# Gate and up of the feed-forward as seven products for two token groups, direct products for the third

### What does this kernel compute?

```python
D_MODEL, SEQ, DEC_SEQ = 1024, 128, 1024          # 128 context tokens and 1024 latent tokens
D_FF = 2816

def swiglu(h, w_in, w_out):
    gate, up = jnp.split(h @ w_in, 2, axis=-1)   # w_in: 1024 x 5632
    return (jax.nn.silu(gate) * up) @ w_out      # w_out: 2816 x 1024

def layer_forward(x, cond, p, h0):
    sh1, sc1, g1, sh2, sc2, g2 = modulation(cond, p['mod_w'], p['mod_b'])
    h = rms_norm(x, p['mix_pre_g']) * (1.0 + sc1) + sh1
    ...                                          # layer 0: recurrent mixer, layer 1: pooling mixer
    x = x + g1 * rms_norm(y, p['mix_post_g'])
    h = rms_norm(x, p['ffn_pre_g']) * (1.0 + sc2) + sh2
    x = x + g2 * rms_norm(swiglu(h, p['ffn_w_in'], p['ffn_w_out']), p['ffn_post_g'])
    return x, state
```

### What was edited?

The two token groups of 384 latent tokens (the second and the third) are multiplied together with gate and up in a 2 x 2 scheme of seven products (Strassen's in Winograd's form). The 2 x 2 blocks are: of the weights, gate and up by first and second half of the contraction; of the activations, the two groups by first and second half of the contraction. One product of the scheme has 4 contraction tiles, so per 128 hidden features the two groups take 7 x 4 x 3 = 84 matmuls of 384 columns where the direct form has 2 x 2 x 8 x 3 = 96. The down products stay direct. The first group (which holds the context tokens) keeps direct products.

What comes with it:

- Each layer now takes all 11 blocks for the first group and then all 11 blocks for the two others, instead of the mixed order. Every block's weights are thus loaded and split twice per layer (44 blocks in all; before there were 46 block loads).
- Weights go through a ring of six slots of 128x512. Of the seven weight factors four are sums (S1 to S4), made by GpSimd from the raw blocks; three are raw blocks. ScalarE makes the high part, GpSimd the low part of five and VectorE of two.
- The four sums of the activations (T1 to T4) are made and split once per layer.
- Seven additions on VectorE per 128 hidden features put the seven results together from PSUM into SBUF; ScalarE copies the first one.
- Gate and up of 128 features come in two loads of 512 KB with rows of 512 bytes, where a 1 MB load of gate or of up alone had rows of 1 KB. Modulation weights (layer 0 from tile 20 on, all of layer 1) come in quarters of 256 KB on ScalarE's queue.
- In layer 0 the first group has 392 columns and the third 376 (products padded to 384) from the out-projection on.
- All rows of the norms are now spread by one matmul with ones. The special end of the last group is gone: both groups of the pair end in the last block, one after the other, and each is turned and stored in the same way.

```diff
-STEPS = [[(0, (0, 1)), (0, (2,))] + together(range(1, NB - TURN)) + snake(list(range(NB - TURN, NB))),
-         snake(list(range(TURN_BACK))) + together(range(TURN_BACK, NB - TAIL)) + snake(list(range(NB - TAIL, NB)))]
+RING, SEG = 6, 512
+STEPS = ([(0, b, (0,)) for b in range(NB)] + [(0, b, PAIRED) for b in range(NB)]
+         + [(1, b, (0,)) for b in range(NB)] + [(1, b, PAIRED) for b in range(NB)])
...
+A11, S1, A12, S2, S4, S3, A22 = range(7)
+B11, T1, B21, T2, B22, T3, T4 = range(7)
+SUMS = (S1, S2, S4, S3)
+HELD_AFTER = 0
...
+def on_dve(seg):
+
+    kind = seg[0][0]
+    if kind == "gu":
+        return seg[1] in ((A11, S3) if is_pair(seg) else (3,))
+    if kind == "down":
+        return len(STEPS[seg[0][1]][2]) == 1 and seg[1] == 3
+    return False
...
+def slot_free(seg):
+
+    q = SEGS[seg]
+    return SEG_LAST[SEG_LIST[q - RING]] if q >= RING else ("wout", NG - 1, 2 * (q // 2) + 3)
...
+FACTOR_BANKS = ((0, 1, 2, 3, 4, 5, 2), (0, 1, 3, 4, 5, 2, 3))
+PAIR_OUT_BANKS = (0, 1, 4, 5, 2, 3)
...
+                if item[0] == "gu":
+                    layer, b = STEPS[item[1]][:2]
+                    for up in range(2):
+                        c0 = up * DFF + (HB * b + item[2]) * P
+                        sp.dma_start(raw[:, s, up * GC // 2:(up + 1) * GC // 2].rearrange("p (k n) -> p k n", k=KT),
+                                     a[f"l{layer}_ffn_w_in"][:, c0:c0 + P].rearrange("(k p) n -> p k n", p=P)
+                                     ).then_inc(raw_landed[s], 16)
...
+            def ffn_factor(key):
+
+                s, j, i = key[1:]
+                layer, seg = STEPS[s][0], segments_of(key)[0]
+                bank_free(key)
+                if s == STEP_OF[layer, 1][0] and j == 0:
+                    pe.wait_ge(combo_lo, combos(layer, i, COMBO_PARTS - 1))
+                pe.wait_ge(*seg_ready(seg))
+                product(bank[BANK[key]][:, 0:GT], lambda k: weights(seg, k), lambda k: factor(i, k), range(4)
+                        ).then_inc(done, 1)
...
+            def factor_sums():
+                for u in PAIR_UNITS:
+                    s, j = u
+                    for i in range(7):
+                        yield
+                        dve.wait_ge(done, DONE["P", s, j, GSUM_AFTER[i]])
+                        if i in (U2, GATE1):
+                            dve.wait_ge(copied, UNIT_NO[u] + 1)
+                            x = hid[:, HID_TILE[1], 0:GT]
+                        else:
+                            dve.wait_ge(*read(("gsum", u, GSUM_OF[i])))
+                            x = hid[:, GSUM_TILE[GSUM_OF[i]], 0:GT]
+                        dve.tensor_tensor(hid[:, GSUM_TILE[i], 0:GT], x, bank[BANK["P", s, j, GSUM_WITH[i]]][:, 0:GT], ALU.add
+                                          ).then_inc(gsummed, 1)
...
+            def segment_sums():
+                for seg in SUM_LIST:
+                    granule = seg[0]
+                    out = seg_f32(seg)
+                    yield
+                    raw_wait(pool, granule)
+                    pool.wait_ge(done, DONE[slot_free(seg)])
+                    if seg[1] == S1:
+                        x, z, kind = raw_block(seg, 2), raw_block(seg, 3), ALU.add
+                    elif seg[1] == S2:
+                        pool.wait_ge(seg_sum, SUM_NO[granule, S1])
+                        x, z, kind = seg_f32((granule, S1)), raw_block(seg, 0), ALU.subtract
+                    elif seg[1] == S4:
+                        pool.wait_ge(seg_sum, SUM_NO[granule, S2])
+                        x, z, kind = raw_block(seg, 1), seg_f32((granule, S2)), ALU.subtract
+                    else:
+                        x, z, kind = raw_block(seg, 0), raw_block(seg, 2), ALU.subtract
+                    pool.tensor_tensor(out, x, z, kind).then_inc(seg_sum, 1)
```

More of the change, by code:

```diff
@@ L115, in wout_tile, with wout_last @@
     return 2 * WOUT_LOADS[WOUT_TURNS[g][i // 2]] + i % 2
[L118 to L124, removed]
+def wout_last(n):
+    g = max(g for g in range(NG) if n in WOUT_TURNS[g])
+    return ("wout", g, 2 * WOUT_TURNS[g].index(n) + 1)
+A11, S1, A12, S2, S4, S3, A22 = range(7)
+B11, T1, B21, T2, B22, T3, T4 = range(7)
+BLOCK = {A11: 0, A12: 1, A22: 3}
@@ new lines, with segments_of @@
+PRODUCTS = product_order()
+DONE = {key: n + 1 for n, key in enumerate(PRODUCTS)}
+def segments_of(key):
+    kind = key[0]
+    if kind in ("gate", "up"):
+        return [(("gu", *key[1:]), 2 * (kind == "up") + half) for half in range(2)]
+    if kind == "P":
+        return [(("gu", key[1], key[2]), key[3])]
+    if kind == "out":
+        return [(("down", key[1]), 2 * (key[3] // 4) + j) for j in range(HB)]
+    if kind == "pool":
+        return [(("pool", key[1]), key[2] // 2)]
+    return []
@@ L137, in stream_order @@
     order += [("w_out", 4), ("w_out", 5)]
[L138 to L144, removed]
+    for item in GRANULES:
+        before = ("down", item[1] - 1)
+        if item[0] == "gu" and before in GRANULES and before not in order:
+            order.append(before)
+        if item not in order:
+            order.append(item)
     return order
@@ L218 @@
 O_WOUT = O_XIN + 2 * T // P
[L219 to L241, removed]
@@ L244 @@
[L244 to L263, removed]
-    return banks
@@ L267 @@
[L267 to L284, removed]
@@ L287 @@
[L287 to L293, removed]
@@ new lines, in product_banks @@
+def product_banks():
+    banks, direct = {}, 0
+    for n, key in enumerate(PRODUCTS):
+        kind = key[0]
+        pair = kind in ("P", "out") and len(STEPS[key[1]][2]) == 2
+        if kind == "wout":
+            banks[key] = n % 6
+        elif kind == "gate":
+            banks[key] = 2 * (direct % 2)
+        elif kind == "up":
+            banks[key] = 2 * (direct % 2) + 1
+            direct += 1
+        elif kind == "P":
+            banks[key] = FACTOR_BANKS[key[2]][key[3]]
+        elif kind == "pool":
+            after_pair = len(STEPS[next(s for s, g in POOL_AFTER.items() if g == key[1])][2]) == 2
+            banks[key] = ((2, 3, 4, 5) if after_pair else (0, 1, 4, 5))[key[2] % 4]
+        elif pair:
+            banks[key] = PAIR_OUT_BANKS[(key[3] + KT * (key[2] == PAIRED[0])) % 6]
+        elif len(STEPS[key[1] + 1][2]) == 2:
+            banks[key] = (4, 5, 3, 2)[key[3] % 4]
+        else:
+            banks[key] = (4, 5, 2, 3)[key[3] % 4]
+    return banks
@@ new lines, in read_by, with bank_readers @@
+def read_by(key):
+    kind = key[0]
+    if kind == "P":
+        u = key[1:3]
+        return [("gsum", u, i) for i in range(7) if GSUM_WITH[i] == key[3]] if key[3] else [("copy", u)]
+    if kind == "out":
+        return [("fresh", key) if key in FRESH_NO else ("add", key)]
+    return [{"wout": ("take", *key[1:]), "gate": ("silu", (*key[1:], 0)), "up": ("mul", (*key[1:], 0)),
+             "pool": ("ptake", *key[1:])}[kind]]
+def bank_readers():
+    readers, last = {}, {}
+    for key in PRODUCTS:
+        readers[key] = last.get(BANK[key], [])
+        last[BANK[key]] = read_by(key)
+    return readers
@@ L312, in norm_cols, with staging_tiles @@
+READERS = bank_readers()
+def staging_tiles():
+    tiles, before, last = {}, {}, {}
+    for key in HIDS:
+        tiles[key] = 2 * (DIRECT_NO[key[:2]] % 2) if key[:2] in DIRECT_NO else HID_TILE[key[2]]
+        before[key] = last.get(tiles[key])
+        last[tiles[key]] = key
+    return tiles, before
+STAGING, STAGED_BEFORE = staging_tiles()
 def norm_cols(g, n):
@@ L371, in merged @@
     return upto
-def at_once(pieces):
-    for _ in pieces:
-        pass
 ENDLESS = 1e9
[L380 to L397, removed]
-    later = [WEIGHT[i] for i in STREAM[Q["down", layer, own(layer, s)] + 1:] if i[0] != "mod"]
-    return later[:3 if (layer, s) in POOL_AFTER else 2]
@@ new lines, in junction, with last @@
+        post("junction", g, 5)
+        sq = squares("junction", g, 6, lambda m: [("new", g, 5, m)])
+        store("junction", g, 5)
+        norm("junction", g, 6, sq)
+        split("junction", g, 6)
+    def last(g):
+        after_layer("last", g, 1, 7)
+        for i in range(N_TURNS):
+            op("PE", ("last", g), ("turn", g, i), 0.6, ("new", g, 7, 3 + 4 * (i // 3)), ("turned", g, i - 1) if i and g == 0 else None,
+               ("turned", NG - 1, i) if g == 1 else None)
+            op("ACT" if g == 0 or i % 2 == 0 else "DVE", ("turned", g), ("turned", g, i), 0.8, ("turn", g, i))
@@ new lines, in work @@
+    for g in range(NG):
+        first(g)
+    combos(0)
+    for g in range(NG):
+        junction(g)
+    combos(1)
+    for g in range(NG):
+        last(g)
+    return ops
+URGENCY = {"PE": {"main": 1}, "POOL": {"sum": 0, "lo": 0},
+           "ACT": {"copy": 0, "silu": 0, "hidhi": 0, "take": 1, "fresh": 1, "wsplit": 1, "mixed": 1, "hi": 1},
+           "DVE": {"gsum": 0, "mul": 0, "hidlo": 0, "lo": 1, "wsplit": 1, "mixed": 1, "add": 1, "mods": 3}}
+MARGIN = {"PE": {"main": 0.1, "mods": 1.5}, "POOL": {}, "ACT": {}, "DVE": {}}
@@ new lines, in program @@
```

(57 more changed lines are left out.)

2317 lines of the change are left out of this document (1158 added, 1159 removed).

### What does the profiler show before the change?

The page is one execution under the profiler, slowest core; times in us unless marked ns, Lnnn a source line. Parts: engine busy times, 40 slices in busy tenths (PEclk is TensorE's granted clock), DMA queues, the critical chain, the costliest instruction groups (busy, mean ns, idle before and its releaser), DMA issues.

```text
span 2259.2 us, 31518 instructions
## 1 busy us (share of the span) xinstructions
PE 2228.7 (99%) x12816; PEld 2170.7 (96%) x12816; DVE 1366.6 (60%) x2288; ACT 884.5 (39%) x1226; POOL 715.0 (32%) x310
## 2 busy tenths in 40 slices
PE   8999999999999999999999999999999999999998
PEld 4988899999999999999999998999999999999998
DVE  6689855667757656533476577778465244443247
ACT  4587862444111111222354546644443323111234
POOL 3500012452121021332544645552353234121232
PEclk9999999999999999999999999999999999999999
DMA  9323233442433233343343444453344133321323
GB/s 303 122 78 106 96 122 136 137 143 72 131 112 114 94 111 112 116 139 110 112 141 122 149 157 129 152 175 104 125 156 131 57 132 130 112 75 56 103 94 121
DMA packets 211697, 276.12 MB, mean 122 GB/s; under 512 B 4776, under 2 KB 194784, under 8 KB 211040
## 3 DMA queue, kind: packets, MB, share of 16 engines
q1 hardware_dynamic: 183056, 224.36, 30.3%
q10 hardware_dynamic: 26768, 40.30, 5.2%
q0 software_dynamic: 1728, 9.44, 1.1%
HBM read 245.76 MB, written 28.32 MB: 121 GB/s over the span
## 4 chain that ended last, share of the span: by engine, by line
PE 87%; DVE 5%; issue 3%; ACT 2%; POOL 1%; DMA 1%; SPq 0%; ACTq 0%; POOLq 0%; DVEq 0%
PE bank L1042 83%; PE bank L1072 2%; PE bank L1097 1%; DVE y L2142 1%; POOL acc L2682 1%; POOL w_lo L2665 1%; DVE pool_sum L2551 1%; DMA mod_stage<-in_l_mod_w 0%; DMA raw<-in_l_ffn_w_out 0%; ACT w_hi L1488 0%; PE bank L1117 0%; DVE hid_lo L2465 0%; PE bank L1128 0%; DVE y L2127 0%; DVE mod_sum_norms L2039 0%
## 5 line engine op out<-in xcount | busy, mean ns | idle before, releaser
L1042 PE MATMUL bank<-mv_hi,w_hi 128*128 128x384 f32 (+2 forms) x2736 | 924.6, 338 | 5.0 <-DVE mv_lo L2179 2.8
L1042 PE MATMUL bank<-mv_lo,w_hi 128*128 128x384 f32 (+2 forms) x2736 | 917.6, 335 | 0.0
L1042 PE MATMUL bank<-mv_hi,w_lo 128*128 128x384 f32 (+2 forms) x2736 | 917.6, 335 | 0.0
L2665 POOL TENSOR_TENSOR w_lo<-raw,w_hi 128x2048 fp32r<-128x2048 f32 x106 | 492.3, 4649 | 1160.0 <-ACT w_hi L1488 1128.8
L1042 PEld LDWEIGHTS bank<-mv_hi,w_hi 128*128 128x128 f32 x2736 | 514.7, 188 | 11.4 <-issue 6.1
L1042 PEld LDWEIGHTS bank<-mv_lo,w_hi 128*128 128x128 f32 x2736 | 514.8, 188 | 0.8
L1042 PEld LDWEIGHTS bank<-mv_hi,w_lo 128*128 128x128 f32 x2736 | 514.5, 188 | 0.0
L1488 ACT ACTIVATE w_hi<-raw 128x2048 fp32r<-128x2048 f32 x159 | 299.7, 1910 | 391.7 <-DMA raw<-in_l_ffn_w_out 220.9
L1042 PE MATMUL bank<-hid_hi,w_hi 128*128 128x384 f32 (+2 forms) x1056 | 361.5, 342 | 6.2 <-DVE hid_lo L2465 2.8
L1042 PE MATMUL bank<-hid_hi,w_lo 128*128 128x384 f32 (+2 forms) x1056 | 355.7, 337 | 0.0
L2485 DVE TENSOR_TENSOR y<-y,bank 128x384 f32<-128x384 f32 (+2 forms) x480 | 258.6, 553 | 160.4 <-PE bank L1042 160.4
(11 more groups left out here) (163 smaller groups left out, 1818.2 us busy)
## 6 DMA issues: line engine op xcount, KB each, us to landing
raw<-in_l_ffn_w_in SPq DMA_DIRECT2D x92, 1024.0 KB, 5.1
raw<-in_l_ffn_w_out SPq DMA_DIRECT2D x46, 1024.0 KB, 4.9
raw<-in_l_mod_w SPq DMA_DIRECT2D x42, 1024.0 KB, 5.1
residual<-y ACTq DMA_DIRECT2D x10, 1536.0 KB, 6.8
x_old<-residual ACTq DMA_DIRECT2D x10, 1536.0 KB, 7.1
raw<-in_l_w_in SPq DMA_DIRECT2D x8, 1024.0 KB, 5.5
mod_stage<-in_l_mod_w SPq DMA_DIRECT2D x6, 1024.0 KB, 12.5
raw<-in_l_w_out SPq DMA_DIRECT2D x6, 1024.0 KB, 5.4
```

The costliest lines, as they stand in the source:

```text
L1042: last = pe.matmul(out, w, x, start=start and n == 0, stop=stop and n == len(steps) - 1)
L2665: pool.tensor_tensor(w_lo[:, slot(w), :], raw[:, q % 2, :], w_hi[:, slot(w), :].bitcast(F32), ALU.subtract).then_inc(w_lo_pool, 1)
```

### What were the times without the change?

| | |
|---|---|
| time, median of 3 runs | 2263.65 us (2259.98 to 2266.5) |
| span of the profiled execution | 2259.2 us |
| PE busy | 2228.7 us (99%), 12816 matmuls |
| PE weight loads busy (beside the matmuls) | 2170.7 us (96%), 12816 |
| DVE busy | 1366.6 us (60%) |
| ACT busy | 884.5 us (39%) |
| POOL busy | 715.0 us (32%) |
| granted TensorE clock, all 40 slices | 9 tenths or more of full speed |
| DMA | 276.12 MB, mean 122 GB/s |

### Faster or slower?

New time over old: 1.0266, so slower.

The changed kernel takes 2324.95 us (median of 4 runs, 2317.33 to 2327.1) against 2263.41 us before: ratio 1.0266, 95% interval 1.0245 to 1.0287. It is slower by 61.5 us, where 2200 us was forecast.

The account below looks back on a forecast made before the run. The prediction took TensorE to bound the feed-forward: 2264 us, minus 92 for matmuls removed, plus 5 for added columns, 12 for waits and phase changes, and 11 for the end gave 2200 us, range 2178 to 2238.

Parts of the forecast that it names:

- The matmuls saved: Gate and up of the pair, both layers: 528 fewer matmuls at 0.174 us each, minus 92 us, all on the path.
- The step that failed: Pair blocks: VectorE has about 9 us of work per 14.6 us of products, so it fits.
- the 12 us allowed for all waits and phase changes: Feed-forward: GpSimd's occasional overruns from norms' sums, weight loads and phase changes together add 12 us.
- wider first group: Layer 0's first group: 8 more columns, about 2% of 72 x 22 matmuls, plus 5 us.
- GpSimd's time per 512 columns: Pair blocks: about 1.4 us by interpolation, 31 us per block, just fitting 33 to 36 of 46 us.
- The way to slower that the prediction named: Pair blocks: GpSimd's 512-column operations take 1.9 us beside busier VectorE, losing 130 us or more, about 2320 us; slower 0.07.
- The end: Last product to span's end: two groups' scalings and updates, turning and stores take 31 us, before 19.4; plus 11 us.

### Why was the prediction wrong?

The prediction was 2200 us, the result 2325 us. The main cause: in the changed kernel VectorE operations that read only SBUF wait for the GpSimd operation beside them, and with these waits VectorE is full wherever it also has the modulation sums and norms to do, and holds up TensorE. With GpSimd's subtractions and sums replaced by fills that read nothing (which leaves that part of the computation out), the kernel took 2180.1 us, 145 us less, with the same instructions on VectorE and TensorE.

- The matmuls saved (528 at 0.174 us, 92 us on the path): right as a price, where VectorE has room. With fills, direct products for the pair took 2264.6 us and the scheme 2180.1 us, 84.5 us apart. With the subtractions in place the same exchange went the other way: 2307.3 us direct, 2325.0 us with the scheme.
- The step that failed: that VectorE, with about 9 us of work per 14.6 us of products, fits, and with it the 12 us allowed for all waits and phase changes. The step counted the seven sums of the scheme (553 ns each, which is right: 548 ns), the hidden values and two low parts, and put at nothing the 448 late modulation operations, the norms that share the phases, and any wait for GpSimd. Measured, a modulation sum took 770 ns in the mean (481 ns before, 506 ns with the fills), a product of hidden values with both sources in SBUF 945 ns (548 ns for an addition from PSUM). In a stretch of the pair's phase of layer 0 VectorE was busy for 373 of 400 us, 142 us of it with modulation sums, and TensorE for 355 us. In a stretch of layer 1's pair phase without such sums (1930 to 2230 us) VectorE was busy for 181 of 300 us, the share that the prediction had, and TensorE for all 300 us, although the product of hidden values took 1475 ns there in the median: where VectorE had room, the same waits cost no time.
- Most of the loss against the kernel before doesn't need the scheme. The new blocks and order with direct products for the pair in both layers took 2307.3 us, 46 us more than the kernel before (2261.4 us on that chip), and with GpSimd's low parts as fills 2264.6 us, 2.6 us more (2262.0 us). The prediction had 12 us for all of that.
- The rows could have warned: in the kernel before the update of y with all sources in SBUF stood at 961 ns beside 553 ns for the addition from PSUM. The prediction used both numbers as prices of different operations. The first holds waiting already: in the kernel before this line reached 4526 ns, about as long as one of GpSimd's operations of 2048 columns (4649 ns), and in the changed kernel it took 607 ns in the mean at the end of the span, where GpSimd had little to do, and 859 ns over the whole span. The 420 modulation sums of the kernel before took 469 to 490 ns, without a single long one, so hardly any can have met a GpSimd operation that holds it up (an inference from their durations); in the new order of work they meet.
- What the waits cost: TensorE's idle time rose by 105 us (30.5 to 135.5 us), where 23 us (12 for waits, 11 for the end) had been allowed. And its matmuls became slower: it was busy for 2186.8 us, with fills for 2139.6 us at the same count, 47 us. After gaps the granted clock fell (0.976 over the span against 0.990 with the fills; 12 matmuls took 4.05 us instead of 2.24 us behind one gap); that this accounts for all of the 47 us is not shown. The sum: -92 + 5 (wider first group) + 105 (idle) + 45 (busy time above 2228.7 - 92 + 5) is 63 us, the 63.1 us between the profiled spans. Since the last term is what is left over, the sum closes by construction; the 47 us from the run with fills are the independent number beside it.
- GpSimd's time per 512 columns (1.4 us): right, 1.43 us, and its share of a pair block did fit, since TensorE waited for its parts for 10.8 us only. The way to slower that the prediction named, 1.9 us per operation and 2320 us, comes near the measured time by luck, since its mechanism is not the one: GpSimd was hardly late, it held VectorE up.
- The end (31 us from the last product to the end of the span): right in sum, 32.7 us, though the updates of y that it priced at 961 ns took 607 ns there.
- Moving work shows the sign. 66 low parts moved from VectorE to GpSimd cost 50 us (2374.7 us); 66 others moved from GpSimd to VectorE gained 31 us (2293.6 us). If VectorE's own load alone counted, both would have gone the other way. In the first move TensorE's waits for GpSimd's parts rose from 10.8 to 35.2 us, so part of that loss is GpSimd's lateness; in the second they did not fall (12.3 us), while a modulation sum's mean fell from 770 to 707 ns. With the modulation sums cut to 16 of 256 columns (the rest left out) the kernel took 2266.5 us and a sum still 460 ns in the mean, mostly waiting.
- What stays open: the fills are also shorter than the subtractions (0.53 against 1.43 us), and fills of the same length were not run, so a part of the 145 us may be GpSimd's own time; TensorE's waits for its parts, 10.8 us in the changed kernel and 3.7 us with the fills, say that it is small. Open too is how much a better order could win back. An order planned from longer costs took 2348.1 us. One planned with these waits was 9 us slower in one kernel (2302.7 against 2293.6 us) and 4 us faster in another (2256.8 against 2260.7 us). An order as in the kernel before, with the sums kept away from GpSimd altogether, was not tried.

The Trainium skill ("SBUF — State Buffer", section "Who interferes with whom") states that a VectorE instruction with two SBUF inputs contends with a GpSimd instruction that reads SBUF, not with one that only writes it, and calls the contention an exclusive lock. The traces agree: 1291 ns beside GpSimd operations of 1.39 us and 3568 ns beside ones of 4.58 us for what takes 485 ns alone, and 506 ns in the mean where GpSimd's weight work was fills (its norms' sums, which read, stayed). They also show that the lock did not cost both alike: GpSimd's operations grew by 9% only.

Where layer 0's pair was multiplied directly, the scheme kept for layer 1 alone and the low parts of the first group's down weights made by VectorE, with the order planned with the waits, the kernel took 2256.8 us, 0.3% less than before (ratio 0.9970, 0.9961 to 0.9979). The scheme alone was worth 29.5 of its 46 us in layer 1 (2277.8 against 2307.3 us with direct products in both layers), and cost 47 us in layer 0 (2325.0 against 2277.8 us). It pays where VectorE has room.

### What carries over to other kernels?

A scheme that trades matmuls for elementwise work has to be priced in the phase in which it runs, with all that VectorE does there, and each operation's sources belong to the price: beside a busy GpSimd an operation that reads only SBUF took up to about one GpSimd operation more here, at 16 columns as at 256. Work moved from VectorE to GpSimd can then make the kernel slower (50 us here). What kept the price of one operation down in these runs: shorter GpSimd operations, a source in PSUM, and an order in which the two don't meet, as for the modulation sums of the kernel before. When one line's duration has a minimum and a maximum that are far apart (409 and 1581 ns here), ask what ran beside the long ones before using the mean.

### What did the runs show of the hardware?

- The wait is per operation, not per column: modulation sums of 16 columns took 162 ns at the least and 1351 ns at the most, those of 256 columns 409 and 1581 ns.
- The wait grows with the length of GpSimd's operation (1291 ns beside 1.39 us, 3568 ns beside 4.58 us), while GpSimd loses 9% (1274 to 1394 ns).
- Operations with one SBUF source can wait too: the first sum of a modulation tile, a tensor with a scalar, took 339 ns at the least and 1424 ns at the most in the changed kernel, and still 1102 ns at the most with the fills. What it waited for was not traced.
- Gaps of TensorE are paid twice: with most of the waits gone, the same 12194 instructions kept it busy for 47 us less, at a mean clock of 0.990 instead of 0.976.
